# FFN input projection: high and low part of the tokens in one matmul of 512 columns

## What was changed

In all FFN blocks but the first, the tokens' high and low parts lie side by side (`hHL`), and one matmul over the high weights moves both, 512 columns, into the two halves of a PSUM bank. The low weights still move the high part alone, 256 columns, into the first half. A block now needs four banks: the two of its PSUM tensor and two of the side banks. VectorE adds the two halves with a reduction and scales afterwards. The loop over blocks begins one block later, the side banks are taken before the second block and given back in the last, and the row with `rstd` moves from side bank 0 to side bank 2.

```diff
-    g += [("ffn", b, 4, "T") for b in range(FT // 2)]
+    g += [("ffn", b, 4, "T" if b == 0 else "C") for b in range(FT // 2)]
...
-FFN_FIRST = 1
+FFN_FIRST = 2
...
-        hH_t, hL_t = sb("hH", KT * T, F32R), sb("hL", KT * T, F32R)
+        hHL_t = sb("hHL", KT * 2 * T, F32R)
...
-        hH, hL = v3(hH_t[:, :], KT), v3(hL_t[:, :], KT)
+        hHL = hHL_t[:, :].rearrange("p (k s t) -> p k s t", k=KT, s=2)
+        hH, hL = hHL[:, :, 0, :], hHL[:, :, 1, :]
...
-        S = [ctx.enter_context(nc.psum_tensor(f"S{i}", [P, 512], F32)) for i in range(4)]
+        SS = ctx.enter_context(nc.psum_tensor("S", [P, 2048], F32))
+        S = [SS[:, 512 * i:512 * (i + 1)] for i in range(4)]
...
+                if kind == "ffn" and b == 1 and c == 0:
+                    for bank in range(4):
+                        take(lay, bank)
...
+                elif layout == "C":
+
+                    banks = [dst[:, 0:512], dst[:, 512:1024], S[2 * pair], S[2 * pair + 1]]
+                    for m in range(4):
+                        for kk in range(UT):
+                            mm(v3(banks[m], 2), wH[:, slot, kk, P * m:P * (m + 1)], hHL[:, UT * c + kk, :, :],
+                               first_unit and kk == 0, False)
+                    pe.wait_ge(l_done[slot], use(lay, u) + extra_u + 2)
+                    for m in range(4):
+                        for kk in range(UT):
+                            ins = mm(banks[m][:, 0:T], wL[:, slot, kk, P * m:P * (m + 1)], hH[:, UT * c + kk, :], False,
+                                     last_unit and kk == UT - 1)
...
-                    take(lay, 0)
+                    take(lay, 2)
...
-                        ins = mm(S[0][:, P * t:P * (t + 1)], ones, rdiag[:, t, :], True, True)
+                        ins = mm(S[2][:, P * t:P * (t + 1)], ones, rdiag[:, t, :], True, True)
...
-                v.tensor_tensor(v3(sg[:, 0:512], 2), v3(PS[pair][:, 0:512], 2), r2, ALU.mult)
-                dve.drain().then_inc(gate_scaled, 1)
-                v.tensor_tensor(v3(hid, 2), v3(PS[pair][:, 512:1024], 2), r2, ALU.mult).then_inc(psum_free[pair], 1)
+                if GROUPS[g][3] == "C":
+                    gates = PS[pair][:, :].rearrange("p (m s t) -> p m t s", m=2, s=2)
+                    ups = SS[:, 1024 * pair:1024 * (pair + 1)].rearrange("p (m s t) -> p m t s", m=2, s=2)
+                    v.tensor_reduce(gate, gates, AX.X, ALU.add)
+                    dve.drain()
+                    v.tensor_tensor(gate, gate, r2, ALU.mult)
+                    dve.drain().then_inc(gate_scaled, 1)
+                    v.tensor_reduce(v3(hid, 2), ups, AX.X, ALU.add).then_inc(psum_free[pair], 1)
+                    dve.drain()
+                    if b == N_FFN - 1:
+                        for bank in range(4):
+                            dve.sem_inc(side_free[bank], 1)
+                    v.tensor_tensor(v3(hid, 2), v3(hid, 2), r2, ALU.mult)
...
-                            v.tensor_copy(rstd, S[0][:, 0:T]).then_inc(side_free[0], 1)
+                            v.tensor_copy(rstd, S[2][:, 0:T]).then_inc(side_free[2], 1)
```

More of the change, by code:

```diff
@@ L262, in pool_splits @@
     return u % 2 == 1 and u >= 2 * RING and not mixing
-SIDE_USES = [29, 25, 29, 22]
+SIDE_USES = [29, 26, 31, 23]
 PAR_LOADS, ROW_LOADS = 7, 7
@@ L1392, in hidden @@
                 pair = g % 2
-                n = N_FFN * lay + (g - GI["ffn", 0]) + 2 * extra
+                b = g - GI["ffn", 0]
+                n = N_FFN * lay + b + 2 * extra
                 r2 = rstd.unsqueeze(1).broadcast_to([P, 2, T])
+                gate = v3(sg[:, 0:512], 2)
                 wait_full(dve, lay, g, 2 * extra)
-                v.tensor_tensor(v3(sg[:, 0:512], 2), v3(PS[pair][:, 0:512], 2), r2, ALU.mult)
-                dve.drain().then_inc(gate_scaled, 1)
-                v.tensor_tensor(v3(hid, 2), v3(PS[pair][:, 512:1024], 2), r2, ALU.mult).then_inc(psum_free[pair], 1)
+                if GROUPS[g][3] == "C":
[11 more added lines that the diff above has]
+                    v.tensor_tensor(v3(hid, 2), v3(hid, 2), r2, ALU.mult)
+                else:
+                    v.tensor_tensor(gate, v3(PS[pair][:, 0:512], 2), r2, ALU.mult)
+                    dve.drain().then_inc(gate_scaled, 1)
+                    v.tensor_tensor(v3(hid, 2), v3(PS[pair][:, 512:1024], 2), r2, ALU.mult).then_inc(psum_free[pair], 1)
                 dve.drain()
```

## The program it belongs to

```python
h = rms_norm(x, ffn_norm_g[i])
gate, up = split_cols(h @ w_ffn_in[i], (FFN_HIDDEN, FFN_HIDDEN))
x = x + (jax.nn.silu(gate) * up) @ w_ffn_out[i]
```

## Baseline

| | before |
|---|---|
| time, median of 3 | 1439.89 us (1439.86 to 1440.32) |
| span of the profiled execution | 1438.7 us |
| TensorE matmul busy | 1417.2 us (99%), 8861 instructions |
| TensorE weight load busy | 1266.6 us (88%) |
| VectorE busy | 937.6 us (65%) |
| ScalarE busy | 876.4 us (61%) |
| GpSimd busy | 337.1 us (23%) |
| chain that ended last, share of TensorE | 98% |

### Its profile

How to read it: one execution, slowest core, us unless ns; L and a number is a source line. 1 busy time by engine, 2 the same in 40 slices (tenths; PEclk the granted TensorE clock), 3 DMA queues, 4 the chain that set the end, 5 groups by cost and what they waited for, 6 DMA issues and landing times.

```text
span 1438.7 us, 25282 instructions
## 1 busy us (share of the span) xinstructions
PE 1417.2 (99%) x8861; PEld 1266.6 (88%) x8877; DVE 937.6 (65%) x1223; ACT 876.4 (61%) x1408; POOL 337.1 (23%) x161
## 2 busy tenths in 40 slices
PE   7999999999999999999999999999999999999997
PEld 7899888888888889998899998988888888999986
DVE  5478475787998446554444764668889875565543
ACT  7576667886755455445466665678777464544453
POOL 0410000010023344444423000001110244354442
PEclk9999999999999999999999999999999999999999
DMA  7655445475665655556555554454777556555664
GB/s 247 191 174 162 131 119 148 141 215 195 210 191 177 189 177 162 177 183 239 179 179 180 163 162 119 140 172 124 221 190 227 170 176 190 162 176 180 195 225 146
DMA packets 158496, 255.48 MB, mean 178 GB/s; under 512 B 12729, under 2 KB 58923, under 8 KB 158379
## 3 DMA queue, kind: packets, MB, share of 16 engines
q1 hardware_dynamic: 157819, 252.84, 57.4%
q10 hardware_dynamic: 560, 1.18, 0.2%
HBM read 252.80 MB, written 1.18 MB: 177 GB/s over the span
## 4 chain that ended last, share of the span: by engine, by line
PE 98%; ACT 1%; DVE 0%; DMA 0%; DVEq 0%; issue 0%; ACTq 0%; SPq 0%
PE PS L609 85%; PE S L609 9%; PE S L616 1%; PE S L820 0%; PE S L885 0%; PE S L791 0%; DMA regA<-in_mem_dram 0%; PE S L761 0%; PE S L811 0%; ACT regB L996 0%; DVE wL L1312 0%; DVEq L1388 0%; ACT hH L1003 0%; ACT wH L921 0%; ACTq L998 0%
## 5 line engine op out<-in xcount | busy, mean ns | idle before, releaser
L921 ACT CAST wH<-w_raw 128x1024 fp32r<-128x1024 f32 x443 | 457.5, 1042 | 427.2 <-PE PS L609 374.4
L1312 DVE TENSOR_TENSOR wL<-w_raw,wH 128x1024 fp32r<-128x1024 f32 (+1 forms) x331 | 459.5, 1393 | 355.3 <-ACT wH L921 333.8
L1240 POOL TENSOR_TENSOR wL<-w_raw,wH 128x1024 fp32r<-128x1024 f32 (+1 forms) x112 | 285.5, 2550 | 409.7 <-ACT wH L921 409.6
L609 PE MATMUL PS<-hH,wH 128*128 128x256 f32 (+1 forms) x1488 | 370.9, 287 | 0.0
L609 PE MATMUL PS<-hL,wH 128*128 128x256 f32 (+1 forms) x1488 | 365.2, 283 | 0.0
L609 PEld LDWEIGHTS PS<-hH,wH 128*128 128x128 f32 (+1 forms) x1488 | 283.9, 191 | 3.3 <-issue 2.7
L609 PEld LDWEIGHTS PS<-hL,wH 128*128 128x128 f32 (+1 forms) x1488 | 284.2, 191 | 0.6
L609 PE MATMUL PS<-wH,actH 128*128 128x512 f32 x560 | 223.9, 400 | 0.0
L609 PE MATMUL PS<-wH,actL 128*128 128x512 f32 x560 | 218.5, 390 | 0.0
L609 PE MATMUL PS<-hH,wL 128*128 128x256 f32 (+1 forms) x1488 | 211.0, 283 | 0.0
L609 PEld LDWEIGHTS PS<-hH,wL 128*128 128x128 f32 (+1 forms) x1488 | 192.0, 191 | 0.0
(11 more groups left out here) (237 smaller groups left out, 1533.5 us busy)
## 6 DMA issues: line engine op xcount, KB each, us to landing
w_raw<-in_w_in_dram SPq DMA_DIRECT2D x192, 512.0 KB
w_raw<-in_w_ffn_in_dram SPq DMA_DIRECT2D x176, 256.0 KB
w_raw<-in_w_branch_dram SPq DMA_DIRECT2D x64, 512.0 KB
w_raw<-in_w_ffn_out_dram SPq DMA_DIRECT2D x44, 512.0 KB
w_raw<-in_w_mem_kv_dram SPq DMA_DIRECT2D x35, 512.0 KB
regA<-cs_rows SPq DMA_DIRECT2D x64, 256.0 KB, 4.7
w_raw<-in_w_out_dram SPq DMA_DIRECT2D x16, 512.0 KB
regA<-in_mem_dram SPq DMA_DIRECT2D x6, 512.0 KB, 4.8
```

The lines of the kernel that those rows point to most:

```text
L609: return nc.tensor.matmul(o, l, r, start=first, stop=last, skip_group_check=True)
L921: nc.scalar.copy(wH[:, slot].rearrange("p k c -> p (k c)")[:, q], raw[:, slot].rearrange("p k c -> p (k c)")[:, q]).then_inc(h_done[slot], 1)
L1240: nc.gpsimd.tensor_tensor(wL[:, slot].rearrange("p k c -> p (k c)")[:, q], raw[:, slot].rearrange("p k c -> p (k c)")[:, q], wH[:, slot].r ...
L1312: v.tensor_tensor(wL[:, slot].rearrange("p k c -> p (k c)")[:, q], raw[:, slot].rearrange("p k c -> p (k c)")[:, q], wH[:, slot].rearrange ...
```

## On the chip

The edit cost 2.8% of the run time.

| | before | after |
|---|---|---|
| time, median | 1439.89 us | 1480.67 us (1479.55 to 1481.17, five executions) |
| ratio to before, 95% interval | | 1.0282 (1.0271 to 1.0293) |
| span of the profiled execution | 1438.7 us | 1477.8 us |
| TensorE matmul busy | 1417.2 us | 1422.3 us (96%) |
| VectorE busy | 937.6 us | 1024.0 us (69%) |

The account below looks back on a forecast made before the run. The prediction took TensorE to bound the kernel: 1439.9 - 8.4 (matmuls) + 2.0 (wait on the copied rstd row) + 0.3 (late splits) = 1433.8 us, range 1431.4 to 1438.0.

Parts of the forecast that it names:

- Fewer microseconds on TensorE: FFN matmuls in ten of eleven blocks: one of 512 columns replaces two of 256, 13 ns less each, 8.1 to 8.5 us.
- The wait on the copied row: Before each layer's first combined block, TensorE stalls about 1.0 us until VectorE has copied rstd; 2 us in all.
- The price of a reduction: VectorE's hidden step: a reduction over 1024 inputs takes 1.2 us; with separate scalings the step gets 2.5 us longer.
- the way named as the strongest to the other side: Strided-pair reductions take twice the estimate, GpSimd's split is late about 2 us in 20 blocks: about 1470 us; slower 0.08.
- Little slack, but no stall: GpSimd's next weight split ends about 9.5 us after a block's end, needed at 10.1; 0.3 us added for late ones.

## Looking back

### Why the prediction was wrong

The main cause of the slowdown: VectorE's longer hidden step pushed its round of work past TensorE's, because VectorE's operations on two SBUF tiles and GpSimd's weight splits hardly run at the same time. The reductions and their separate scalings cost 45 us (1435.5 us with the old hidden step on the same matmuls, which leaves out the product with the tokens' low part, 1480.7 with the new one), and with GpSimd's splits in the FFN given to VectorE 35 of them were gone (1445.7 us). The matmuls themselves did what they were meant to. Below, a combined block is one with the 512-column matmuls, and a round is the time from the start of one hidden step of VectorE's to the start of the next.

- **Fewer microseconds on TensorE: right in kind, a little too large.** Said: 8.1 to 8.5 us, from 240 ns for two matmuls of 256 columns and 227 for one of 512. Measured: a unit of 24 matmuls took 2.88 us before and one of 16 takes 2.79, 7.0 us over 80 units. Eight of 227 ns and eight of 120 would make 2.78; the first four of a unit, which follow matmuls of 256 columns, take 0.93 us and not 0.91.
- **The wait on the copied row: right.** Said: 1.0 us a layer. Measured: an idle time of 1.12 us before the second layer's first combined block, which ends 0.20 us after the end of the copy.
- **The price of a reduction: right.** Said: 1.2 us, estimated from 0.68 us for 512 inputs. Measured: 1.21 and 1.23 us, never stretched, also over strided pairs. So the way named as the strongest to the other side, reductions of twice the price, didn't happen; that its 1470 us came near the measured time was luck.
- **"Little slack, but no stall": the step that failed.** The prediction put VectorE's longer hidden step at 0.3 us in its sum, since GpSimd's next split would be done 9.5 us after a block's end and be needed at 10.1; the runs put it at 45. The step followed one path, from the end of a block through ScalarE's copy to GpSimd's next split, and took two things for granted: that the hidden step starts as soon as TensorE ends a block, and that a split takes what it took before. VectorE's whole round was not added up. Between two hidden steps VectorE has to make two splits, and the second hidden step can't start before. The first combined block bore the prediction out: its hidden step still waited 0.43 us for TensorE (1284.63). From the next on it didn't: the starts lie 13.44, 13.54, 13.57 and 13.52 us apart, and so on to the last block, and from the first of them to the last the chain of waits has no matmul in it. A late hidden step makes ScalarE's copy late and with it the casts behind it; so of TensorE's waits in the round from 1311.61 to 1325.18 the longer was for high weights (1.50 us) and the shorter for low ones (0.37), where the prediction had looked at low weights alone. Nine such rounds a layer, each 2.36 us over the 11.17 that TensorE needs, make 42 of the 45 us in two layers.
- **Why the round is 13.5 us and not less.** In that round, the hidden step takes 6.7 us, 1.0 of it a wait for ScalarE's copy; then VectorE waits 1.0 us for the cast of its unit; then come two splits, 5.9 us where two alone take 2.4 (1.22 each where GpSimd made none). GpSimd makes two in the same time: from its start at 1318.44 to VectorE's end at 1325.26 are 6.8 us, and alone the four splits take 2.4 + 2.4 + 1.2 + 1.2 = 7.2 (GpSimd's take 2.40 us each in the down projection, where no split of VectorE's meets them). Two engines together gained almost nothing over one after the other. In the kernel before the same turns are taken (of the two splits of VectorE's in a block one took 2.6 us beside GpSimd, the other 1.22 to 1.61, once 2.14), but VectorE was busy for 6.75 us of an 11.52 us round and the rest hid it. ScalarE's casts are not what stretches the splits: without GpSimd's, four splits in 4.63 us (from 1330.19) went beside four casts in 3.89 (from 1329.11).

The turns are also taken where the splits stand elsewhere. When ScalarE made two of its casts ahead of its copy, so that GpSimd could begin earlier, the splits of VectorE got 1.9 us shorter and a product of two SBUF tiles in the hidden step, which met GpSimd's split there, 1.9 us longer (2.60 instead of 0.69); the kernel took 1474.5 us. With two matmuls of 256 columns in place of one of 512 it took 1481.6: TensorE no longer set the time.

The Trainium skill, page "SBUF — State Buffer", section "Who interferes with whom", states this: a VectorE instruction with two SBUF inputs contends with a GpSimd instruction that reads SBUF, while one with at most one SBUF input, outside VectorE's two-port performance modes, does not; the port pair that the two engines share is, in its words, "an exclusive lock". The traces agree for a product of two SBUF tiles and for the splits (2.60 us against 0.69, and about 2.95 against 1.22), and the product, which began during GpSimd's split, ended 0.56 us after it. An operation with one tile in PSUM and one in SBUF went beside GpSimd unstretched, as the Trainium skill has it; timelines of the kernel after, down projection, GpSimd and VectorE:

```profile
1447.06 2.40 POOL L1257 TENSOR_TENSOR wL<-w_raw,wH 128x1024 fp32r<-128x1024 f32 x1 [3.50 <-ACT wH L938]
...
1447.76 0.88 DVE L1337 SCALAR_TENSOR_TENSOR actL<-S,small,actH 128x256 fp32r<-128x256 f32 x2 [2.24 <-ACT actH L1006]
1450.24 1.23 DVE L1329 TENSOR_TENSOR wL<-w_raw,wH 128x1024 fp32r<-128x1024 f32 x1 [1.61 <-ACT wH L938]
```

The two of 256 elements took 0.88 us inside GpSimd's 2.40, and 0.88 also at 1438.69, where GpSimd had no split. For reductions no run here shows it either way: at 1.21 to 1.23 us they were never stretched, but none of them met a split of GpSimd's. That VectorE's wait is a wait for a port is the Trainium skill's account; the runs show the lengths.

What stays open: with all splits on VectorE, every second round had 0.53 us of waiting for a cast, and whether another order of casts would bring that kernel under 1439.9 us wasn't tried.

### What to carry to other kernels

Before work goes to an engine that is "65% busy", add up what it must do between two of its waits, with the waits for its partners, and compare the sum with the round of the engine that sets the pace; here 11.2 us stood against 13.5. Count operations of VectorE on two SBUF tiles and GpSimd's splits, which read SBUF too, as one queue: a split that took 2.4 us on GpSimd held VectorE up for as much as 1.9 us, and took 1.22 us when VectorE made it itself. A saving of 11 ns per pair of matmuls, 7 us in all, leaves no room for 2.5 us of VectorE work per block unless that work has room of its own.

### What the runs showed of the hardware

- One matmul of 512 columns costs 227 ns and two of 256 columns 240 ns, each with its own weight load, at a granted clock of 1.00. So putting one for two in eight pairs of a unit, which drops eight of its 24 weight loads, gave 3% of the unit's time (2.79 us for 2.88).
- A reduction of 1024 fp32 inputs from two strided PSUM halves into 512 outputs takes 1.21 to 1.23 us on VectorE, less than twice the 0.68 us of one over 512 inputs; a split of 1024 elements takes 1.22 and a scaling of 512 takes 0.69.
- A VectorE product of two SBUF tiles that takes 0.69 us alone took 2.60 when it began 0.64 us after a split of GpSimd's, and ended 0.56 us after that split.
- Giving VectorE twice the splits and GpSimd none made the same kernel 35 us faster (1445.7 against 1480.7 us).
